# A 2-layer hybrid decoder step on 8 cores: the norms' reciprocal root made by a logarithm and an exponential on ScalarE

## What was changed

ScalarE takes the logarithm of mean + eps into `rs`, waits for its own write, and then takes the exponential of -0.5 times it, in place; the signal that VectorE waits for (`nrm_rs`) now comes from that. VectorE's reciprocal and its wait are gone in all five norms. The bank is free after the logarithm, as it was after the root.

```diff
     def norm_act_root(nm, n):
         a, b = TILES[nm][n]
         act.wait_ge(*at("nrm_mm", (nm, n, 3)))
-        act.activation(out=rs[n][:, 0:b - a], in_=bank[at_bank["nrm", nm, n]][:, 0:b - a], func=AF.Sqrt,
-                       bias=eps[:, 0:1]).then_inc(*up("nrm_sqrt", (nm, n)))
-
-    def norm_dve_root(nm, n):
-        a, b = TILES[nm][n]
-        dve.wait_ge(*at("nrm_sqrt", (nm, n)))
-        dve.reciprocal(out=rs[n][:, 0:b - a], in_=rs[n][:, 0:b - a]).then_inc(*up("nrm_rs", (nm, n)))
+        act.activation(out=rs[n][:, 0:b - a], in_=bank[at_bank["nrm", nm, n]][:, 0:b - a], func=AF.Ln,
+                       bias=eps[:, 0:1]).then_inc(*up("nrm_ln", (nm, n)))
+        act.wait_ge(*at("nrm_ln", (nm, n)))
+        act.activation(out=rs[n][:, 0:b - a], in_=rs[n][:, 0:b - a], func=AF.Exp, scale=-0.5).then_inc(
+            *up("nrm_rs", (nm, n)))
...
     def beside_dve(nm, k, step):
         n, j = divmod(k, 4)
         if n == 3:
-            norm_dve_root(nm, 2)
             for c4 in range(4):
                 step(2, c4)
         elif n and j:
-            if j == 1:
-                norm_dve_root(nm, n - 1)
             for c4 in ((0,), (1, 2), (3,))[j - 1]:
                 step(n - 1, c4)
...
             for j in FIRST[:FREE]:
                 dve_ada(0, j)
-            for n in range(nt):
-                norm_dve_root(nm, n)
             for k in range(8):
```

More of the change, by code:

```diff
@@ L384, in norm_pe_mean @@
         ins.then_inc(*up("nrm_mm", (nm, n, c4)))
-        busy[7] = ("nrm_sqrt", (nm, n))
+        busy[7] = ("nrm_ln", (nm, n))
     def norm_act_root(nm, n):
@@ L528, in pe_mean @@
             at_bank["nrm", nm, n] = q
-            busy[q] = ("nrm_sqrt", (nm, n))
+            busy[q] = ("nrm_ln", (nm, n))
         def dve_pair(k):
```

## The program it belongs to

```python
def rms_norm(x, g):
    xf = x.astype(jnp.float32)
    y = xf * lax.rsqrt(jnp.mean(xf * xf, axis=-1, keepdims=True) + EPS)
    return (y * g.astype(jnp.float32)).astype(x.dtype)

def block(x, c, ...):                        # twice (DEPTH = 2), D_MODEL = 2048, D_FF = 5632
    sh1, sc1, gt1, sh2, sc2, gt2 = jnp.split(jax.nn.silu(c) @ w_ada + b_ada, 6, axis=-1)
    h = rms_norm(x, g1) * (1 + sc1) + sh1
    z = h @ w_in                             # q, k, v, gu, gv
    ...                                      # windowed attention; gelu, spatial gate
    x = x + gt1 * (mix @ w_out)
    h2 = rms_norm(x, g2) * (1 + sc2) + sh2
    f, conv_state = conv_ffn(h2, conv_prev, w_gate, w_up, conv_w, conv_b, w_down)
    x = x + gt2 * f
    ...
y = rms_norm(x, g_final)                     # after the last layer
```

## Where the time went without the edit

| what | value |
|---|---|
| time, median of 3 runs | 3159.59 us (3159.05 to 3347.23) |
| span of the profiled execution, slowest core (all: 3162.2 to 3174.3) | 3174.3 us |
| PE busy | 2953.2 us, 93% |
| DVE busy | 1774.1 us, 56% |
| ACT busy | 919.1 us, 29% |
| chain that ended last | PE 85%, DMA 8%, DVE 3%, ACT 2%, issue 1% |
| root on ACT (L390) and reciprocal on DVE (L396), each | 16 instructions, median 562 ns and 2508 ns |

### Profiler output for the unedited kernel

The page is one execution under the profiler, slowest core; times in us unless marked ns, Lnnn a source line. Parts: engine busy times, 40 slices in busy tenths (PEclk is TensorE's granted clock), DMA queues, the critical chain, the costliest instruction groups (busy, mean ns, idle before and its releaser), DMA issues.

```text
span 3174.3 us, 59805 instructions; the slowest of 8 cores (3162.2 to 3174.3 us)
## 1 busy us (share of the span) xinstructions
PE 2953.2 (93%) x22034; PEld 1844.9 (58%) x22076; DVE 1774.1 (56%) x4436; ACT 919.1 (29%) x1997; POOL 148.8 (5%) x285
## 2 busy tenths in 40 slices
PE   2199999999999999999999789999999999999996
PEld 1155556656666666666666444566666666666664
DVE  0657853564555555555545588557455555555546
ACT  3247850251111111111114478505211111111124
POOL 0100000000000000000000000000000000000000
PEclk7599999999999999999999899999999999999998
DMA  9975679577876776767787811563783443334425
GB/s 229 167 125 83 91 148 204 95 123 120 133 108 106 119 117 99 117 107 122 107 127 97 150 29 31 110 153 75 141 139 69 78 80 71 68 75 81 80 42 107
DMA packets 59931, 343.46 MB, mean 108 GB/s; under 512 B 5592, under 2 KB 20216, under 8 KB 23808
## 3 DMA queue, kind: packets, MB, share of 16 engines
q0 software_dynamic: 40208, 286.64, 55.3%
q1 hardware_dynamic: 19440, 52.99, 6.9%
HBM read 607.30 MB, written 21.01 MB: 198 GB/s over the span
## 4 chain that ended last, share of the span: by engine, by line
PE 85%; DMA 8%; DVE 3%; ACT 2%; issue 1%; SPq 0%; DVEq 0%; ACTq 0%; POOL 0%; POOLq 0%
PE P L1690 21%; PE P L1702 21%; PE P L1653 17%; PE P L1401 7%; DMA ring<-w_all 6%; PE P L943 4%; PE P L1674 4%; PE P L809 3%; PE P L678 3%; PE P L318 2%; PE P L777 2%; DMA x_keep<-xT 2%; ACT Pr L1022 1%; PE P L382 1%; PE P L922 0%
## 5 line engine op out<-in xcount | busy, mean ns | idle before, releaser
L1369 DVE SCALAR_TENSOR_TENSOR xT<-P,modT,xT 128x386 f32<-128x386 f32 (+5 forms) x1152 | 682.8, 595 | 540.1 <-PE P L1653 376.8
L1748 ACT ACTIVATE c<-P,table_s 128x386 f32<-128x386 f32 (+3 forms) x264 | 172.0, 653 | 1169.8 <-PE P L1690 1169.8
L1653 PE MATMUL P<-gT,ring 128*128 128x386 bf16 (+2 forms) x2784 | 488.4, 318 | 0.0
L1690 PE MATMUL P<-hT,ring 128*128 128x388 bf16 (+2 forms) x2928 | 484.6, 320 | 0.0
L1702 PE MATMUL P<-hT,ring 128*128 128x386 bf16 (+2 forms) x2928 | 478.9, 318 | 0.0
L1702 PEld LDWEIGHTS P<-hT,ring 128*128 128x128 bf16 x2928 | 285.5, 97 | 167.7
L1690 PEld LDWEIGHTS P<-hT,ring 128*128 128x128 bf16 x2928 | 285.3, 98 | 167.8 <-issue 2.7
L1653 PEld LDWEIGHTS P<-gT,ring 128*128 128x128 bf16 x2784 | 270.8, 97 | 161.0
L1797 DVE TENSOR_TENSOR gT<-c,P 128x386 bf16<-128x386 f32 (+2 forms) x264 | 141.0, 535 | 371.3 <-PE P L1702 337.5
L1690 PE MATMUL P<-hT,far 128*128 128x388 bf16 (+2 forms) x1296 | 213.5, 318 | 0.0
L1702 PE MATMUL P<-hT,far 128*128 128x386 bf16 (+2 forms) x1296 | 212.5, 317 | 0.0
(11 more groups left out here) (198 smaller groups left out, 3142.9 us busy)
## 6 DMA issues: line engine op xcount, KB each, us to landing
ring<-w_all POOLq DMA_DIRECT2D x210, 1024.0 KB, 13.8
far<-w_all POOLq DMA_DIRECT2D x52, 1024.0 KB, 12.4
away<-w_all POOLq DMA_DIRECT2D x10, 1024.0 KB, 14.4
xT<-x SPq DMA_DIRECT2D x4, 2320.0 KB, 45.6
xT<-x SPq DMA_DIRECT2D x2, 4060.0 KB, 24.5
y<-xT SPq DMA_DIRECT2D x8, 686.0 KB, 6.8
xT<-x_keep SPq DMA_DIRECT2D x1, 3605.0 KB, 17.6
xT<-x_keep SPq DMA_DIRECT2D x1, 3090.0 KB, 39.7
```

The source lines that it names most:

```text
L1369: ins = dve.scalar_tensor_tensor(out=xT[:, m, xc(a):xc(a) + p], in0=bank[b][:, 0:p], scalar=modT[:, l, gate + m, 0:1], in1=xT[:, m, xc(a): ...
L1653: ins = pe.matmul(bank[b][:, 0:z - a], v[:, k, (m % 8) * 128:(m % 8 + 1) * 128], gT[g % 2][:, k, fw(a):fw(z)], start=(k == 0), stop=(k == 3))
L1690: ins = pe.matmul(bank[b][:, 0:z - a + 2], v[:, k, :], hT[:, k, hc(a) - 2:hc(z)], start=(k == 0), stop=(k == NCH - 1))
L1748: act.activation(out=ring_c(fc, ti)[:, 0:p], in_=bank[b][:, 0:p], func=AF.Identity, bias=tab("cb", l * 44 + fc, l * 44 + fc + 1), scale=ta ...
```

## Expected

TensorE was taken to bound the kernel nearly everywhere, with 85% of the chain that ended last. Gains of 2.6 + 1 + 2.9 = 6.5 us led to a forecast of 3153.2 us, range 3149 to 3158.5.

## On the chip

About level: a run takes 0.32% less time than it did.

Timed side by side in ten executions each, the kernel before took 3160.28 us (median) and the changed one 3152.57 us. The ratio is 0.9968, with a 95% interval of 0.9953 to 0.9983: faster by a few tenths of one per cent, within 2%. A second comparison, made later, gave 3164.52 us for the changed kernel against 3169.93 us for the one before, ratio 0.9982 (0.9972 to 0.9992). The medians are over all executions, while the ratios leave out those in which the cores of a die ran slow at a lower clock, so they are not the quotients of the medians (0.9976 and 0.9983). The kernel before alone took 3160.28, 3170.38 and 3169.93 us in its three comparisons, more apart than the change moves, so the reading goes by stretches between fixed points of the program, not by whole spans.

What follows compares the result with a forecast made beforehand.

Steps and rivals of the forecast that it cites:

- The first norm gives nothing: In the first norm four reciprocals, 8.24 us, leave VectorE, but the chain there is the weight DMA: nothing gained.
- The waits ahead of the gated MLPs: Ahead of each gated MLP TensorE waits 4.60 us for the last squares; 1.3 us gained in each of two layers.
- The change of layers: Between the layers the same shift lets the x_keep stores, 48.98 us of DMA time, begin earlier: 1 us gained.
- The last root: At the end the last reciprocal, 2.29 us, is on the chain; the exponential puts back 0.55, so 1.8 us gained.
- 1.1 for the squares: At the end the reciprocal before the last one goes too, which brings the last squares forward by 1.1 us.
- The table loads: On ScalarE, separate tables for logarithm and exponential would mean up to 32 loads, not five; slower case about 3165 us.

## Afterwards

### Why the prediction was right, and which of its steps missed

**The main cause.** The gain is VectorE's time in the middle of the stage ends. A reciprocal of 2.57 us stood in VectorE's order ahead of additions into xT; ScalarE's last squares and TensorE's last mean wait for those. Without it TensorE's wait falls from 4.60 to 3.05 us ahead of the first gated MLP, and about as much at the three other places. The stretches that end in these waits shrank by 1.6, 1.85, 2.05 and 1.75 us (142.1 to 140.5, 76.2 to 74.35, 124.6 to 122.55, 67.65 to 65.9; medians of eight cores). With a reciprocal of the same size, which nobody reads, put back on VectorE in the first and the middle tile, the four were at 141.7, 75.75, 124.2 and 67.1 us, and the kernel took 0.9994 of the time before, with 1 inside the interval; the whole change gave 0.9968 and 0.9982 in its two comparisons, each with its own kernel before. A fifth to a third of the four gains stays in spite of the unread reciprocals, and what holds it isn't known.

**The first norm gives nothing: right.** The prediction said that the weight DMA hides the 8.24 us of reciprocals taken from VectorE there. With the first norm alone changed the ratio was 1.0002, and the first mixing matmul came at 152.3 us where it came at 152.7 and 152.9 with the old first norm.

**The waits ahead of the gated MLPs: the mechanism right, the size too small.** The prediction took 2.57 us off VectorE ahead of each, let TensorE's own pace take back half, and counted 1.3 us in each layer; the stretches gave 1.6 and 2.05. Left out altogether was the clock. In the kernel before, TensorE's granted clock was at 0.50 around the first matmuls of the second MLP on all eight cores, after a wait of 4.7 us; in the changed one, with a wait of 3.1 us, it stayed at 1.00 there on all eight cores, in both of its profiles, and the stretch from that MLP to its last down projection fell by 1.2 us (877.5 to 876.3). But the shorter wait alone isn't enough. With only the three inner norms changed the wait was as short, and seven of eight cores had the half clock again, a few us later, with a stretch of 878.0 us. And ahead of the first MLP, where the wait fell to 3.05 us, the whole change still had the half clock on seven and on six of eight cores in its two profiles. Why it escapes it at the second isn't known.

**The change of layers: the wrong place, and a gain that did not stay.** The prediction counted 1 us, from x_keep stores that begin earlier. The traces have 1.85 us in TensorE's wait for the last squares, the same mechanism as at the MLPs. Behind it TensorE waits for x_keep, through ScalarE: 6.1 us as a mean of the cores with the inner norms alone changed, against 2.3 to 5.2 us in three kernels beside it whose inner squares come late, and 5.6 against 2.7 us in the second comparison; in the first it was 3.3 against 3.0. From the last down projection of layer 1 to the output projection of layer 2 nothing was gained in the later comparisons (394.2 us with the inner norms changed, 391.0 to 393.8 with the old ones, and 394.2 against 392.1); only the first shows a gain, 394.2 to 388.9 us, and that is more than the change can account for. So the 1 us of the prediction isn't borne out, and its size stays open.

**The last root: the step that failed.** The prediction put the last reciprocal on the chain "with nothing beside it" and counted 1.8 us for it, and 1.1 for the squares. The hand-over did become shorter, by 1.5 us (5.65 to 4.15, from the final mean to the last tile's second multiply), and the squares came 1.75 us sooner. But VectorE alone doesn't set the end there: the stores of y do. With the final norm alone changed, the last multiply came 3.25 us sooner, but the end followed it by 24.7 us, where two kernels beside it with the old final norm have 22.8 and 23.6; the ratio was 0.9995, with 1 inside its interval. With the four stores of y's middle tile left out as well, the end followed by 20.4 us, and the ratio was 0.9976: the last tile's stores queue behind the middle tile's, and the DMA is full until shortly before the end. The last tile's first store took 9.5 us to land with the old final norm, 10.9 with the new one, and 6.2 without the middle tile's stores. In the kernel with the unread reciprocals, where the shorter last root is kept, the end follows by 25.75 us, and from the last down projection to the end it takes as long as with the old final norm (96.9 us against 96.1 and 96.9). What counts at the end is mainly when the middle tile's stores can begin. The first profile of the whole change shows 21.05 us, less than the 23.0 before, but in the second comparison the whole change had 24.8; the cores of one profile spread by up to 8 us here, so the first is put down to its execution.

**The table loads: the risk didn't come.** There are five loads for the root, 1283 ns each, before and after. This bears out the Trainium skill, page "ScalarE: Activation LUTs", section "Table sets: the hidden batching unit": "ln(x) then exp(x)" takes one load, since natural_log_exp_and_others has both. The exponential took 0.49 us at 342 elements, as estimated from the root. The same page of the Trainium skill, section "What ACT_TABLE_LOAD costs", gives 186 ns and 0.833 ns for each element for an activation with immediate operands, an estimate of 0.47 us for it, and the trace agrees.

**The sum.** Predicted were 6.5 us and a time of 3153.2 us (3159.59 less 6.5 is 3153.1); measured were 3152.57 us, 7.7 us by the medians, and 5.4 us in the second comparison. It is right partly because errors cancel. The four stage ends gave 7.25 us where 4.7 were counted (2.6, 1.0 for another reason, and 1.1 of the last squares), the clock another 1.2, and the last root's 1.5 us stood against the 1.8 counted. Taken together that is some 10 us, and part of it was lost again: in the second comparison in the wait for x_keep and in a drain of y that ends 24.8 us after the last multiply. That the first comparison's median came within 1 us of the forecast is therefore in part luck.

### What to carry to other kernels

An instruction on an engine that is half idle can still cost most of its length if it stands in program order ahead of what another engine waits for; look at what stands ahead of the last addition of a stage, not at the busy share. A short chain at the very end of a kernel is worth shortening only if the stores behind it aren't already back to back: read the DMA share of the windows behind the last compute instruction before counting the gain. And a gain ahead of a stage that waits for DMA should be counted as a bound.

### What the runs showed of the hardware that wasn't expected

- A granted clock of 0.50 for some 3.4 us (6.8 on one core) around the start of the second MLP on all eight cores before, and its absence with the whole change on 16 of 16 cores in two profiles; with only the inner norms changed, it came a few us later on 7 of 8. A shorter wait can move such a dip as well as take it away.
- The reciprocal on VectorE costs 2547 ns at 386 elements and 2297 ns at 343, 5.8 ns for each element more; a multiply by a tensor of 1544 elements, four times the size, takes 1768 ns on the same engine. On ScalarE logarithm and exponential together, from 634.54 to 635.72 us, take 1.18 us for those 386.
- The drain of y: with the final norm alone changed, one core's DMA moves 149 to 177 GB/s in the windows from the last multiply on, with its share above 1, and the end comes 19 us after the last compute instruction.
